# Differential attention in another order on all engines: third low parts and queries amid the second maxima, a tile's norm in the following unit

**Profile.** The page is one execution under the profiler, slowest core; times in us unless marked ns, Lnnn a source line. Parts: engine busy times, 40 slices in busy tenths (PEclk is TensorE's granted clock), DMA queues, the critical chain, the costliest instruction groups (busy, mean ns, idle before and its releaser), DMA issues. The chain is left out here.

```text
span 3775.2 us, 51541 instructions
## 1 busy us (share of the span) xinstructions
PE 3334.9 (88%) x17312; PEld 2906.5 (77%) x17312; DVE 2021.8 (54%) x3608; ACT 1153.3 (31%) x2671; POOL 1810.6 (48%) x1686
## 2 busy tenths in 40 slices
PE   6989877477788999999996968888889899999998
PEld 3778646366678999999995746777768899999998
DVE  3789846677743333333326767888874233333333
ACT  4111124466633101110103116888873211101110
POOL 0621116355512455445534527888860354455445
PEclk9999989589999999999998977999999999999999
DMA  5168840300021101110102121000010211101111
GB/s 194 56 244 287 285 151 26 103 16 14 9 95 56 45 34 44 44 44 33 50 17 98 59 83 25 17 17 17 11 76 20 67 43 46 44 34 50 44 39 51
DMA packets 141403, 254.04 MB, mean 67 GB/s; under 512 B 65784, under 2 KB 81432, under 8 KB 137664
## 3 DMA queue, kind: packets, MB, share of 16 engines
q1 hardware_dynamic: 141200, 252.39, 19.7%
q10 hardware_dynamic: 80, 0.08, 0.0%
HBM read 208.30 MB, written 44.91 MB: 67 GB/s over the span
## 5 line engine op out<-in xcount | busy, mean ns | idle before, releaser
L1031 POOL TENSOR_TENSOR x<-x,ff_gated 128x512 f32<-128x512 f32 x396 | 513.0, 1296 | 327.8 <-DVE ff_gated L1151 305.2
L1025 POOL TENSOR_TENSOR ff_lo<-ff_raw,ff_hi 128x1024 fp32r<-128x1024 f32 x132 | 328.9, 2499 | 519.7 <-ACT ff_hi L966 519.7
L1151 DVE TENSOR_TENSOR ff_gated<-ff_y_banks,gate_tokens 128x512 f32<-128x512 f32 x396 | 273.7, 691 | 407.4 <-PE ff_y_banks L1101 407.4
L966 ACT ACTIVATE ff_hi<-ff_raw 128x1024 fp32r<-128x1024 f32 x132 | 137.9, 1061 | 1116.3 <-PE ff_y_banks L1101 720.5
L1130 DVE TENSOR_TENSOR ff_silu<-ff_silu,ff_up_banks 128x384 f32<-128x384 f32 x132 | 72.6, 550 | 718.0 <-PE ff_up_banks L1070 718.0
L1066 PE MATMUL ff_gate_banks<-tokens_hi,ff_hi 128*128 128x384 f32 x1056 | 354.4, 336 | 14.2 <-POOL ff_lo L1025 14.2
L1067 PE MATMUL ff_gate_banks<-tokens_lo,ff_hi 128*128 128x384 f32 x1056 | 354.0, 335 | 0.0
L1067 PE MATMUL ff_up_banks<-tokens_lo,ff_hi 128*128 128x384 f32 x1056 | 353.2, 334 | 0.0
L1066 PE MATMUL ff_up_banks<-tokens_hi,ff_hi 128*128 128x384 f32 x1056 | 352.9, 334 | 0.0
L780 PE MATMUL tile_sum<-w_hi,tokens_hi 128*128 128x512 f32 x720 | 288.6, 401 | 48.8 <-DVE w_lo L811 19.4
L1099 PE MATMUL ff_y_banks<-ff_hi,ff_hidden_hi 128*128 128x512 f32 x792 | 311.1, 393 | 13.1 <-DVE ff_hidden_lo L1134 9.1
(11 more groups left out here) (289 smaller groups left out, 7670.5 us busy)
## 6 DMA issues: line engine op xcount, KB each, us to landing
ff_raw<-in_w_ffn SPq DMA_DIRECT2D x132, 512.0 KB, 3.2
mod_unit<-in_w_mod SPq DMA_DIRECT2D x80, 512.0 KB, 5.6
scratch_mixer_in<-tile_out SPq DMA_DIRECT2D x90, 256.0 KB, 2.6
w_raw<-in_w_in_even SPq DMA_DIRECT2D x14, 1024.0 KB, 9.0
scratch_mod_acc<-qk_work SPq DMA_DIRECT2D x20, 512.0 KB, 6.5
mod_acc_back<-scratch_mod_acc SPq DMA_DIRECT2D x20, 512.0 KB, 4.6
x<-in_x SPq DMA_DIRECT2D x18, 512.0 KB, 7.3
q_double<-scratch_mixer_in SPq DMA_DIRECT2D x72, 128.0 KB, 2.5
```

What stands on the lines that cost most here:

```text
L1025: pool.tensor_tensor(lo[:, u], raw[:, slot], hi[:, u].bitcast(F32), ALU.subtract).then_inc(lo_done, 1)
L1031: pool.tensor_tensor(self.x[:, t, cols], self.x[:, t, cols], y[:, m % YB], ALU.add).then_inc(added, 1)
```

**Starting point.**

| what | value |
|---|---|
| time, median of 3 runs | 3777.93 us (3773.46 to 3785.16) |
| time of the profiled execution | 3777.01 us |
| its span | 3775.2 us, mean granted clock 0.949 |
| PE busy | 3334.9 us (88%) |
| DVE busy | 2021.8 us (54%) |
| POOL busy | 1810.6 us (48%) |
| ACT busy | 1153.3 us (31%) |
| differential attention, first to last minimum of a map | 744.2 to 1038.3 us |

**Task.**

```python
def block_attention(q, k, v, mix):          # swept over 128-query blocks
    ...
    s = jnp.einsum('bqhgcd,bkhcd->bhgcqk', qi, kf)               # c: the two maps
    p = jnp.einsum('bhgcqk,c->bhgqk', jax.nn.softmax(s, axis=-1), mix)
    return jnp.einsum('bhgqk,bkhe->bqhge', p, vf)

mix = jnp.stack([1, -lam_full])
da_o = block_attention(da_q[:, :, :, None], k_all, v_all, mix).reshape(b, s, DA_HEADS, DA_VDIM)
da_o = rms_norm(da_o, P['da_norm_even'][lj]) * (1.0 - lam_init)
```

**Patch.** The order of the work in `step` is another on every engine, and nothing is computed otherwise. VectorE takes the low part of the third transposed group and that of the next queries between the minima of the second map, takes the next unit's first chunk minimum at the end of a step, and the first low part at a step's start. TensorE transposes the next queries after the product of the first group, and the first group of `v` ahead of the last product of `w`. ScalarE takes the first high part of `v` and the output's low part ahead of the second map's exponentials. The norm of a finished tile is cut in two: its squares are taken in the step in which the tile ends, the rest at the start of the following step, into the buffer of the squares; the tile is turned in the step after that, in its first half instead of at its end.

```diff
--- before.py
+++ after.py
@@ -1377,9 +1377,11 @@
             def ends_tile(w):
                 return w is not None and w.h == M - 1
 
+            def norms_tile(w):
+                return w is not None and w.h == 0 and not w.ctx
+
             def turns_tile(w):
-
-                return w is not None and w.h == 0 and not w.ctx
+                return w is not None and w.h == 1 and not w.ctx
 
             with nc.Block() as block:
                 @block.sync
@@ -1417,29 +1419,36 @@
                             pool.wait_ge(summed, base + 3)
                         return sum_
 
-                    def norm_tile(w):
-
-                        t = w.t
+                    def squares(w):
                         pool.wait_ge(o_read, w.n + 1)
+                        if not w.ctx:
+                            pool.wait_ge(on_turned, w.t)
                         pool.tensor_tensor(on2[:], on[:], on[:], ALU.mult).then_inc(squared, 1)
+
+                    def norm_tile(t):
+
                         pool.wait_ge(averaged, t + 1)
                         pool.tensor_tensor(st[:, 2], st[:, 1], self.minus_half[:, 0:M], ALU.pow).then_inc(o_steps, 1)
                         pool.wait_ge(o_steps, t * 2 + 1)
-                        pool.tensor_tensor(on[:], on[:], st[:, 2, :, None].broadcast_to([P, M, P]), ALU.mult).then_inc(o_steps, 1)
+                        pool.tensor_tensor(on2[:], on[:], st[:, 2, :, None].broadcast_to([P, M, P]), ALU.mult).then_inc(o_steps, 1)
                         pool.wait_ge(o_steps, t * 2 + 2)
-                        pool.tensor_tensor(on[:], on[:], self.par("da_norm")[:, None, :].broadcast_to([P, M, P]), ALU.mult).then_inc(normed, 1)
+                        pool.tensor_tensor(on2[:], on2[:], self.par("da_norm")[:, None, :].broadcast_to([P, M, P]), ALU.mult).then_inc(normed, 1)
 
                     def step(x, v, w, nxt):
+                        if norms_tile(w):
+                            norm_tile(w.t - 1)
                         if x is not None:
                             mine = probs(x, 0)[:, 0:x.chunks * x.width]
                             scale = row_sum(x, 0)
                             pool.tensor_tensor(mine, mine, scale.broadcast_to([P, x.chunks * x.width]), ALU.mult).then_inc(scaled, 1)
+                        if ends_tile(w):
+                            squares(w)
+                        if x is not None:
                             scale = row_sum(x, 1)
                             pool.tensor_tensor(scale, scale, self.map_weight[:, 1:2], ALU.mult).then_inc(weighted, 1)
-                        if ends_tile(w):
-                            norm_tile(w)
 
                     over_steps(pool, step)
+                    norm_tile(NL)
 
                 @block.tensor
                 def _(pe):
@@ -1499,7 +1508,7 @@
 
                         pe.wait_ge(normed, t + 1)
                         for i in range(M):
-                            mm = nc.tensor.transpose(qbank[:, i], on[:, i], self.ident)
+                            mm = nc.tensor.transpose(qbank[:, i], on2[:, i], self.ident)
                         mm.then_inc(on_turned, 1)
 
                     def score_chunks(x, first, end, nxt):
@@ -1512,25 +1521,24 @@
                                 scores(nxt, 0)
 
                     def step(x, v, w, nxt):
-
                         half = x.chunks if x is not None else 0
-                        score_chunks(x, 1, half + 1, nxt)
+                        score_chunks(x, 1, half, nxt)
                         turn(w, 2)
+                        if turns_tile(w):
+                            if x is not None:
+                                pe.wait_ge(q_lo, x.n + 1)
+                            turn_tile(w.t - 1)
+                        score_chunks(x, half, half + 1, nxt)
+                        product(w, 0)
                         if nxt is not None:
-
-                            turn_queries(nxt, w.t if w is not None and w.h == 1 and not w.ctx else None)
-                        product(w, 0)
-                        score_chunks(x, half + 1, half + 2, nxt)
+                            turn_queries(nxt, w.t if turns_tile(w) else None)
+                        score_chunks(x, half + 1, min(half + 2, 2 * half), nxt)
                         product(w, 1)
-                        score_chunks(x, half + 2, min(half + 3, 2 * half + 1), nxt)
+                        score_chunks(x, half + 2, 2 * half, nxt)
+                        turn(v, 0)
                         product(w, 2)
-                        score_chunks(x, half + 3, 2 * half + 1, nxt)
-                        turn(v, 0)
+                        score_chunks(x, 2 * half, 2 * half + 1, nxt)
                         turn(v, 1)
-                        if turns_tile(w):
-                            if nxt is not None:
-                                pe.wait_ge(q_lo, nxt.n + 1)
-                            turn_tile(w.t - 1)
 
                     turn_queries(Unit(0, 0, True), None)
                     scores(Unit(0, 0, True), 0)
@@ -1577,19 +1585,19 @@
                         nc.scalar.activation(self.hi[0][:, :, cols], qbank[:], ACT.Copy).then_inc(on_hi, 1)
 
                     def step(x, v, w, nxt):
+                        if turns_tile(w):
+                            tile_hi(w.t - 1)
                         if x is not None:
                             exps(x, 0, v, w)
                         probs_hi(w, 2)
                         if nxt is not None:
                             queries_hi(nxt)
+                        probs_hi(v, 0)
+                        if w is not None:
+                            output_low_part(w)
                         if x is not None:
                             exps(x, 1, v, w)
-                        if w is not None:
-                            output_low_part(w)
-                        probs_hi(v, 0)
                         probs_hi(v, 1)
-                        if turns_tile(w):
-                            tile_hi(w.t - 1)
 
                     queries_hi(Unit(0, 0, True))
                     over_steps(act, step)
@@ -1601,16 +1609,13 @@
                         dve.wait_ge(q_hi, x.n + 1)
                         nc.vector.tensor_tensor(qT_lo[:, x.slot], qbank[:, 0:2], qT_hi[:, x.slot].bitcast(F32), ALU.subtract).then_inc(q_lo, 1)
 
-                    def maximum(x, m, v, w):
-
-
+                    def chunk_minimum(x, n):
+                        dve.wait_ge(s_done, x.s + (n + 1))
+                        nc.vector.tensor_reduce(low[:, n // x.chunks, n % x.chunks:n % x.chunks + 1],
+                                                sbank[:, (x.bank + n) % 4, 0:x.width], AX.X, ALU.min).then_inc(reduced, 1)
+
+                    def minimum(x, m, v):
                         ch = x.chunks
-                        for c in range(ch):
-                            n = m * ch + c
-                            dve.wait_ge(s_done, x.s + (n + 1))
-                            nc.vector.tensor_reduce(low[:, m, c:c + 1], sbank[:, (x.bank + n) % 4, 0:x.width], AX.X, ALU.min).then_inc(reduced, 1)
-                            if m == 0 and c == 0:
-                                probs_lo(w, 0)
                         dve.wait_ge(reduced, x.s + (m + 1) * ch)
                         if v is not None:
 
@@ -1637,8 +1642,8 @@
 
                     def take_output(w):
                         dve.wait_ge(o_low_part, w.n + 1)
-                        if w.h == 0 and not w.ctx:
-                            dve.wait_ge(on_turned, w.t)
+                        if norms_tile(w):
+                            dve.wait_ge(o_steps, w.t * 2)
                         nc.vector.tensor_tensor(on[:, w.h], obank[:, 0:P], low_part[:], ALU.add).then_inc(o_read, 1)
 
                     def mean_squares(t):
@@ -1653,25 +1658,33 @@
                         nc.vector.tensor_tensor(self.lo[0][:, :, cols], qbank[:], self.hi[0][:, :, cols].bitcast(F32), ALU.subtract).then_inc(on_lo, 1)
 
                     def step(x, v, w, nxt):
+                        probs_lo(w, 0)
                         if x is not None:
-                            maximum(x, 0, v, w)
-                        else:
-                            probs_lo(w, 0)
+                            for n in range(1, x.chunks):
+                                chunk_minimum(x, n)
+                            minimum(x, 0, v)
+                        if norms_tile(w):
+                            mean_squares(w.t - 1)
                         if turns_tile(w):
-                            mean_squares(w.t - 1)
+                            tile_lo(w.t - 1)
                         probs_lo(w, 1)
                         mix(v)
                         if x is not None:
-                            maximum(x, 1, v, w)
+                            chunk_minimum(x, x.chunks)
                         probs_lo(w, 2)
                         if nxt is not None:
                             queries_lo(nxt)
```

(9 more changed lines are left out.)

**Forecast.** The prediction took a loop of minima, exponentials and score banks as the bound, no engine being full; 4 x 7.6 + 2.6 = 33.0 us a tile for 36, over 8 tiles 24 us saved, gives 3754 us, range 3738 to 3771.

**Effect.** New time over old: 0.9893, so faster.

The changed kernel took 3738.93 us (median of 4 runs, 3736.01 to 3741.38) against 3778.49 us for the kernel before, a ratio of 0.9893 with a 95% interval of 0.9877 to 0.9908: 40 us less. (The time before is the median of four runs here, of three on the page before.) Each engine is busy as long as before within 0.4%, since the work is the same; the span of the profiled execution went from 3775.2 to 3736.8 us, and the difference lies in the attention stage.

A forecast was written before the change was run, and what follows sets the result against it.

The forecast's parts named there:

- a loop of minima, exponentials and score banks: Differential attention: VectorE's minima release ScalarE's exponentials, these free score banks, next minima follow; 9.0 us a unit, 36 a tile.
- VectorE's two waits: Differential attention: 29.1 us ahead of the outputs and 27.1 us for the turned tile; the change takes both out.
- 7.0 us of VectorE's work a unit: Differential attention: VectorE's busy time, claimed as a floor of about 7.0 us a unit since no work is removed.
- 0.6 us a unit of idle time: Next unit's second and third score chunks still wait for the second exponentials; estimated 0.6 us a unit.
- 2.6 us a tile for statistics and turning: A tile's statistics, high part and GpSimd's norm ahead of the row sums still cost about 2.6 us a tile.
- 7.6 us: Forecast time of one differential attention unit after the change, taken four times in a tile.
- The way to end slower: TensorE's third low part wait enters every unit's loop: 51 us against 24 saved, ending at 3805; chance 0.07 of over 0.3% slower.

**Why the prediction was right, and where its size was off.**

The main cause: VectorE, the busiest engine of the differential attention, lost most of its waits. Before, it was busy 77% of the stage and waited in two places, 29.1 us ahead of the heads' outputs for a low part that ScalarE took only behind the second map's exponentials, and 27.1 us at the end of the step behind each tile, for the transposed tile. After, these waits are 0 and 5.9 us, VectorE is busy 91 to 93%, a tile of four heads takes 30.8 us instead of 35.1 to 36.9, and the kernel 3738.9 us instead of 3778.5. By the tiles of the trace some 7 of these 40 us are TensorE's clock, which no longer falls in the turning units. The Trainium skill, Perfetto Trace Analysis, section "Engine Utilization", says that in a well-optimized kernel at least one engine should approach full utilization; the trace agrees for this stage, where VectorE does so now.

- What bounds the stage. The prediction took it to be a loop of minima, exponentials and score banks with idle time on every engine, and not the work of an engine. Right in that no engine's work was the bound: with the same work the stage went from 294.0 to 255.2 us. The loop itself shows in ScalarE's wait for the minima ahead of the first exponentials, 57.0 us before and 15.1 after.
- Where the gain comes from. It named VectorE's two waits. Right in both. With the output's low part and the first high part of the next head put back behind the second exponentials, the wait ahead of the outputs was there again (36.8 us) and the kernel took 3785.3 us, 46 more than the changed one; TensorE waited another 26.6 us there for the low part of a transposed group, and how the 46 us are shared between the two pieces is open. With the tile's norm and turning left in their old places, VectorE waited 13.5 us for the turned tile and 11.0 for the squares, and the kernel took 3768.3 us, 29 more.
- How much returns. Here it missed in size. It took 7.0 us of VectorE's work a unit as the floor, added 0.6 us a unit of idle time that would stay and 2.6 us a tile for statistics and turning, and came to 33.0 us a tile and 24 us saved. Measured were 30.8 us a tile and 40 us saved. Against its 7.6 us the two ordinary units take 7.2 to 7.3, and against its 2.6 us the two units with the tile's work add about 1.8. A fault of the sum itself stands behind both: 7.0 us is an average over a tile, so it already holds VectorE's work for the tile, and the 2.6 us count that again. In the changed kernel VectorE works 6.7 to 6.8 us in an ordinary unit and 7.3 in the other two, so that about 1.1 of the 2.2 us too much are counted twice. The 0.6 us of idle time is nearly right: 0.4 to 0.5 us remain in an ordinary unit. In the whole tile VectorE idles 2.5 us, where the sum left it 5.0. The measured time, 3738.9 us, lies less than 1 us inside the lower edge of the predicted range of 3738 to 3771, so the range only just held.
- A part of the old time that the sum did not tell apart. In the kernel before, TensorE's granted clock fell in the turning unit of six of the eight tiles. Five of these units took 12.1 to 12.6 us and the stage's first 11.5, where the two in which it did not fall took 11.0: 7 us in all. VectorE's work was the same in a unit with and one without the fall (7.86 and 7.87 us). In the changed kernel the clock stays at 1.00 from the second head of the stage's first tile on. This is read from the tiles of one trace; a kernel with the clock alone changed was not run.
- The way to end slower. The prediction's rival was that the low part, now ahead of the second exponentials, would bring TensorE's wait for the third low part into every unit's loop, for 51 us. The mechanism is real, at a lower price: with that low part, and the next queries' behind it, put back behind the second minimum on VectorE, TensorE waited 35.9 us for low parts and ScalarE 48.8 us for the product, and the kernel took 3771.1 us, 32 more than the changed one and still 7 less than the one before. It did not come about because the change moves both: VectorE's third low part now comes in time for ScalarE's new order, and TensorE's wait for low parts is 7.5 us.

What the prediction had no word for is that the parts do not add up. The new order of the units alone saved 10 us, the moved norm and turning alone 2 us, which is within the measurement, and both together 40. Two places were isolated that tie them. In the old order TensorE transposes the next queries ahead of the product, and when the turning is moved in front of them it stands up to 1.7 us until the turned tile has left the shared bank; with the queries behind the product, one line, the moved turning saved 6 us instead of 2, a difference known to a few us only. In the new order the faster VectorE comes to a tile's statistics before GpSimd has the squares; with the squares put back behind the second map's factor it waited 1.57 us a tile, TensorE's clock fell behind that in four tiles of eight, and the kernel took 3756.2 us, 17 more than the changed one. Put back one at a time, the pieces cost 46, 32, 29 and 17 us, and the squares' 17 are part of what the norm and turning's 29 put back. The first three, which do not overlap, make 107 us, well over twice what the whole change gains: any one piece missing gives up between two fifths and all of the gain. With the queries' line the parts alone come to 16 us, though the new order holds that line too; how the other 24 or more are shared out was not tried.

**What to carry to other kernels.**

In a software pipeline over several engines, look for the busiest engine's waits and ask which engine's place in its own order ends them, then move the producer and whatever the producer itself waits for together: a producer moved ahead of its own input only moves the wait, as where ScalarE's early low part waited 48.8 us for a product whose own input came late. Do not judge the parts of such a reordering one at a time from the old order; 2 and 10 us became 40. The floor of such a stage is the busy time of its busiest engine, and here a tile came within 2.5 us of the 28.2 us of VectorE's work, from 7.5 to 9.2 us before. When such a floor is an average over unlike units, it already holds the rare work, which must not be added a second time.

**What the runs showed of the hardware.**

A wait of TensorE can cost it its clock as well, and the same wait does not always do so. The stretches of the kernel before around one turning step, and the same place one tile later, where the clock did not fall:

```profile
848.00:850.00 2.00, 0.97 (x7) 0.97 (x8) 1.27 (x4) 1.49 (x5) 1.84 (x4) 0.96 0.00 0
850.00:852.00 2.00, 2.00 (x11) 1.90 (x10) 0.00 (x0) 0.98 (x5) 1.92 (x2) 0.50 0.00 0
852.00:854.00 2.00, 2.00 (x10) 1.81 (x8) 0.31 (x1) 1.07 (x2) 1.42 (x5) 0.68 0.00 0
...
884.00:886.00 2.00, 0.51 (x4) 0.51 (x5) 1.74 (x5) 1.03 (x3) 1.84 (x4) 1.00 0.00 0
886.00:888.00 2.00, 2.00 (x18) 1.97 (x18) 0.00 (x0) 1.75 (x7) 1.84 (x3) 1.00 0.00 0
```

TensorE's 0.97 and 0.51 us in the thin stretches differ only by where the cuts of 2 us fall. What TensorE did is the same in both places, a wait of 2.08 us for a low part and then the same products:

```profile
849.03 0.39 PE L1494 MATMUL o_bank<-values_hi_lo,pT_hi 128*128 128x256 f32 x1 [2.08 <-DVE pT_lo L1635]
...
850.46 1.48 PE L1480 MATMUL turn_banks<-params,first_map 128*128 128x128 f32 x6
...
885.49 0.39 PE L1494 MATMUL o_bank<-values_hi_lo,pT_hi 128*128 128x256 f32 x1 [2.08 <-DVE pT_lo L1635]
...
886.66 0.82 PE L1480 MATMUL turn_banks<-params,first_map 128*128 128x128 f32 x6
```

In the first place the granted clock went to 0.50, its lower level of 1.2 GHz, while TensorE was busy again, and the six transposes of the maps took 1.48 us, against 0.82 us a tile later at full clock. The unit took 12.35 us with the fall and 11.01 without it. The Trainium skill, TensorE: Matmul & The Clock Gate, Part 1, says that "the default state is throttled, and activity releases the throttle"; the trace agrees in that the clock fell behind this wait and came back while TensorE was busy (0.68 in the stretch from 852 us, then 1.00), and that in the changed kernel, with 43 to 44 of 50 us busy, it stays at 1.00.
